# Cached-value pages laid as 64 lines of two tokens, two sequences on the partitions, one accumulator bank

**Profile.** The page is one execution under the profiler, slowest core; times in us unless marked ns, Lnnn a source line. Parts: engine busy times, 40 slices in busy tenths (PEclk is TensorE's granted clock), DMA queues, the critical chain, the costliest instruction groups (busy, mean ns, idle before and its releaser), DMA issues.

```text
span 2275.5 us, 32056 instructions
## 1 busy us (share of the span) xinstructions
PE 1696.9 (75%) x11231; PEld 718.6 (32%) x11231; DVE 1125.0 (49%) x2718; ACT 370.3 (16%) x791; POOL 1241.9 (55%) x1076
## 2 busy tenths in 40 slices
PE   8999898783788777789999877886666123337878
PEld 2455775440112443333334433331212000001212
DVE  2543698889404776481006676780000455550362
ACT  1222243310000122221223322210000000000000
POOL 0000074676777768566568788675233544554765
PEclk9999998896999978899999888898888555557999
DMA  5005495999999999999999999999999999999988
GB/s 227 23 21 185 127 370 194 334 346 362 375 404 382 355 393 399 395 371 398 399 398 391 398 399 400 399 373 368 402 401 401 409 404 404 404 392 368 363 332 330
DMA packets 258555, 784.77 MB, mean 345 GB/s; under 512 B 36593, under 2 KB 45450, under 8 KB 254938
## 3 DMA queue, kind: packets, MB, share of 16 engines
q0 software_dynamic: 150784, 547.43, 62.4%
q1 hardware_dynamic: 106442, 231.08, 27.1%
q10 hardware_dynamic: 1168, 4.23, 0.5%
HBM read 775.80 MB, written 6.81 MB: 344 GB/s over the span
## 4 chain that ended last, share of the span: by engine, by line
DMA 31%; PE 17%; SPq 16%; POOL 9%; issue 8%; DVE 6%; ACT 1%; POOLq 0%; DVEq 0%; ACTq 0%
DMA arena<-peer_v,idxT 16%; POOL arena L554 9%; DMA arena<-peer_u,eidx 9%; SPq L516 6%; PE ps L1955 5%; SPq L513 5%; SPq L511 4%; DMA arena<-vn_pool 4%; PE ps L2017 3%; DVE arena L1397 2%; PE ps L1882 2%; DMA arena<-kpe_pool 2%; PE ps L2003 1%; PE ps L1757 1%; PE ps L2177 1%
## 5 line engine op out<-in xcount | busy, mean ns | idle before, releaser
L554 POOL DMA_INDIRECT arena<-peer_u,eidx x512 | 675.1, 1319 | 603.0 <-PE ps L1871 276.8
L1397 DVE CUSTOM_DVE_ANT_0 arena<-arena 128x1024 f32<-128x1024 f32 x512 | 619.9, 1224 | 699.2 <-DMA arena<-peer_u,eidx 697.4
L554 POOL DMA_INDIRECT arena<-peer_v,idxT x512 | 513.6, 1003 | 396.1 <-PE ps L1955 295.4
L1955 PE MATMUL ps<-arena 128*32 128x512 f32 x2048 | 548.6, 642 | 104.7 <-DMA arena<-peer_v,idxT 101.5
L2017 PE MATMUL ps<-arena 128*128 128x512 f32 x512 | 294.0, 703 | 81.0 <-DMA arena<-kpe_pool 79.1
L2086 PE MATMUL ps<-arena 128*32 128x512 f32 x512 | 105.3, 894 | 266.3 <-DMA arena<-vn_pool 265.7
L917 ACT ACTIVATE arena<-ps 128x512 f32<-128x512 f32 x256 | 152.8, 597 | 518.4 <-PE ps L2017 518.3
L1955 PEld LDWEIGHTS ps<-arena 128*32 128x32 f32 x2048 | 104.0, 114 | 421.5 <-DMA arena<-peer_v,idxT 342.7
L1642 PE MATMUL ps<-arena 128*128 128x512 f32 (+3 forms) x400 | 171.4, 583 | 0.4 <-DVE arena L1055 0.4
L2017 PEld LDWEIGHTS ps<-arena 128*128 128x128 f32 x512 | 97.2, 211 | 207.5 <-issue 117.0
L2086 PEld LDWEIGHTS ps<-arena 128*32 128x32 f32 x512 | 13.2, 129 | 296.7 <-DMA arena<-vn_pool 147.1
(11 more groups left out here) (313 smaller groups left out, 1550.2 us busy)
## 6 DMA issues: line engine op xcount, KB each, us to landing
arena<-kt_pool SPq DMA_DIRECT2D x256, 320.0 KB
arena<-vn_pool SPq DMA_DIRECT2D x256, 320.0 KB
arena<-w_q SPq DMA_DIRECT2D x16, 1024.0 KB, 20.8
arena<-w_in SPq DMA_DIRECT2D x8, 1236.0 KB, 16.5
arena<-w_o SPq DMA_DIRECT2D x16, 512.0 KB, 6.5
arena<-w_q SPq DMA_DIRECT2D x4, 2048.0 KB, 11.3
arena<-peer_u,eidx POOLq DMA_INDIRECT x512
arena<-peer_v,idxT POOLq DMA_INDIRECT x512
```

The costliest lines, as they stand in the source:

```text
L554: pool.indirect_dma_start(ring[:, q % RING, :], None, table, bass.IndirectOffsetOnAxis(ap=index, axis=0)).then_inc(g[q % RING], 16)
L1397: V_.tensor_tensor_reduce(rows, rows, x, 1.0, 0.0, ALU.mult, ALU.add, acc[:, k:k + 1]).then_inc(u_used, 1)
L1955: return T_.matmul(ps[32 * j:32 * j + 32, i, :], W32[:, j, c, :], ring[:, q % RING, 512 * i:512 * i + 512], start=(c == 0), stop=(c == 31) ...
```

**Timings so far.**

| | us |
|---|---|
| time, median of 3 (2269.91 to 2276.41) | 2272.83 |
| the profiled execution | 2277.3 |
| span of its trace | 2275.5 |
| TensorE matmul busy | 1696.9 (75%) |
| GpSimd busy | 1241.9 (55%) |
| VectorE busy | 1125.0 (49%) |
| ScalarE busy | 370.3 (16%) |
| bytes moved by DMA | 784.77 MB, mean 345 GB/s |

**Task.**

```python
DEC_BATCH = 8; PAST_LEN = 4096; PAGE_SIZE = 128   # 32 pages of 128 tokens for each sequence
...
# cache_mla_latent (pages, 128, 128) and cache_fox_v (pages, 128, 8 heads, 64), read through page_table (8, 32)
p = jax.nn.softmax(s, axis=-1)
return jnp.einsum('bhqs,bshd->bqhd', p.astype(v.dtype), v)
```

**Change tried.** A page is now read as 64 lines of two neighbouring tokens (5,120 bytes) rather than 128 lines of one (2,560 bytes). A page of an even sequence goes to partitions 0 to 63, that of the next sequence to partitions 64 to 127 beside it, so a slot still holds four pages. The transposed probabilities (`pTd`) become block-diagonal: even and odd tokens are transposed apart, ScalarE copies each sequence's 16 rows to its own half of the partitions, and the rest is set to zero once. Sixteen matmuls take a tile of eight pages (two slots) after both slots have landed, and free both at their end; before, eight matmuls took one slot. The sums of all sequences stand in one bank each for values and latents, so VectorE's parity masks at the end go away.

```diff
@@ -140,7 +140,7 @@
         kbuf = part(32, KU * 4 * 640).rearrange("p (i j n) -> p i j n", i=KU, j=4)
         sqd = part(72, 1024).rearrange("p (i n) -> p i n", i=2)
         squares = [part(72, 512), part(74, 512), part(144, 512), part(146, 512)]
-        pTd = part(76, 256).rearrange("p (i n) -> p i n", i=2)
+        pTd = [part(k, 256).rearrange("p (t n) -> p t n", t=2) for k in (76, 31)]
         dcon = part(77, E_END)
         qpz = part(82.625, 64).rearrange("p (i m) -> p i m", i=2)
         wkd = part(83, 512)
@@ -172,7 +172,7 @@
         wvs = part(28, 512)
         xs2 = part(16, D)[0:BD, :]
         selT = part(68, D)[0:BD, :].rearrange("p (t m) -> p t m", t=BD)
-        oY = part(89, 512)
+        own_heads = part(89, 512)
         w8 = part(30, 64)
         pself = part(86, P)[0:BD, :]
         LG = part(168, PAST)
@@ -501,20 +501,32 @@
             sp.dma_start(prow, page_rows).then_inc(dec_in, 16)
             sp.wait_ge(const2_in, 16 * 4)
 
+            def load_values(n):
+
+                i, half, slot = (n - NU) // 2, n % 2, n % KU
+                sp.wait_ge(k_used, n - KU + 1)
+                for j in range(2):
+                    for par in range(2):
+                        e = i * 8 + par * 4 + 2 * half + j
+                        pg = sp.value_load(ptab[0:1, e:e + 1], min_val=0, max_val=vn_pool.shape[0] - 1)
+                        sp.dma_start(kbuf[64 * par:64 * par + 64, slot, 2 * j:2 * j + 2, :]
+                                     .rearrange("p t n -> p (t n)"), vn_pool[bass.ds(pg, 1), :, :]
+                                     .rearrange("a (p t) n -> p (a t n)", t=2)).then_inc(k_in[slot], 16)
+
             def load_unit(n):
-
+                if n >= NU:
+                    load_values(n)
+                    return
                 i, par, slot = n // 2 % NPG, n % 2, n % KU
                 if n >= KU:
                     sp.wait_ge(k_used, n - KU + 1)
                 for j in range(4):
                     e = i * 8 + par * 4 + j
                     pg = sp.value_load(ptab[0:1, e:e + 1], min_val=0, max_val=kt_pool.shape[0] - 1)
-                    src = kt_pool if n < NU else vn_pool
-                    sp.dma_start(kbuf[:, slot, j, :], src[bass.ds(pg, 1), :, :]
+                    sp.dma_start(kbuf[:, slot, j, :], kt_pool[bass.ds(pg, 1), :, :]
                                  .rearrange("a p n -> p (a n)")).then_inc(k_in[slot], 16)
-                    if n < NU:
-                        sp.dma_start(kpb[32 * j:32 * j + RP, slot, :], kpe_pool[bass.ds(pg, 1), :, :]
-                                     .rearrange("a p n -> p (a n)")).then_inc(k_in[slot], 16)
+                    sp.dma_start(kpb[32 * j:32 * j + RP, slot, :], kpe_pool[bass.ds(pg, 1), :, :]
+                                 .rearrange("a p n -> p (a n)")).then_inc(k_in[slot], 16)
 
             for n in range(NU + 2):
                 load_unit(n)
@@ -925,7 +937,12 @@
                     act.wait_ge(pd_ps, s + 2)
                     if s >= 2:
                         act.wait_ge(k_used, NU + 2 * s - 2)
-                    nc.scalar.activation(pTd[:, s % 2, :], ps[:, 2 + s % 2, 0:P], ACT.Copy).then_inc(pd_done, 1)
+                    for par in range(2):
+                        own = slice(16 * par, 16 * par + 16)
+                        last = nc.scalar.activation(
+                            pTd[s % 2][64 * par:64 * par + 64].rearrange("p t (j r) -> p (t j) r", j=4)[:, :, own],
+                            ps[0:64, 2 + s % 2, 0:2 * P].rearrange("p (x r) -> p x r", r=32)[:, :, own], ACT.Copy)
+                    last.then_inc(pd_done, 1)
 
             route_copies(1)
             gelu(0)
@@ -1444,6 +1461,9 @@
 
             def soften_1():
                 dve.wait_ge(chunk_done, NCH)
+                for i in range(2):
+                    V_.memset(pTd[i], 0.0)
+                V_.tensor_tensor(own_heads, dcon[:, E_VE:E_VE + 512], dcon[:, E_VE + 512:E_VE + 1024], ALU.add)
                 step(V_.tensor_tensor_reduce(SA, SA, LG, 1.0, -3e38, ALU.subtract, ALU.max, dsm[:, 38:39]))
                 step(V_.tensor_tensor(dsm[:, 38:39], dsm[:, 38:39], dsm[:, 37:38], ALU.add))
                 step(V_.tensor_tensor(dsm[:, 38:39], dsm[:, 38:39], dsm[:, 32:33], ALU.max))
@@ -1456,8 +1476,6 @@
                                  ALU.mult).then_inc(dq_done, 1)
                 step(V_.tensor_tensor(dsm[:, 39:40], dsm[:, 36:37], dsm[:, 35:36], ALU.add))
                 step(V_.reciprocal(dsm[:, 40:41], dsm[:, 39:40]))
-                V_.tensor_tensor(dsm[:, 41:42], dsm[:, 40:41], dcon[:, E_PAR:E_PAR + 1], ALU.mult)
-                step(V_.tensor_tensor(dsm[:, 42:43], dsm[:, 40:41], dcon[:, E_PAR + 1:E_PAR + 2], ALU.mult))
                 dve.wait_ge(pd_ps, 1)
                 V_.tensor_copy(pself, ps[0:BD, 2, 256:384]).then_inc(dq_done, 1)
 
@@ -1568,12 +1586,8 @@
             u_phase(3, {8: [lambda: add_y(2)], 16: [lambda: copy_idxT(3)], 32: [lambda: finish_gates(3)]})
 
             dve.wait_ge(k_used, 4 * NPG)
-            step(V_.scalar_tensor_tensor(oX, ps[:, 4, :], dsm[:, 41:42], dcon[:, E_VE:E_VE + 512], ALU.mult, ALU.mult))
-            step(V_.scalar_tensor_tensor(oY, ps[:, 5, :], dsm[:, 42:43], dcon[:, E_VE + 512:E_VE + 1024],
-                                         ALU.mult, ALU.mult))
-            V_.tensor_tensor(oX, oX, oY, ALU.add)
-            step(V_.tensor_scalar(oL, ps[:, 6, 0:P], dsm[:, 41:42], None, ALU.mult))
-            V_.scalar_tensor_tensor(oL, ps[:, 6, P:2 * P], dsm[:, 42:43], oL, ALU.mult, ALU.add).then_inc(oL_done, 1)
+            V_.scalar_tensor_tensor(oX, ps[:, 4, :], dsm[:, 40:41], own_heads, ALU.mult, ALU.mult)
+            V_.tensor_scalar(oL, ps[:, 6, 0:P], dsm[:, 40:41], None, ALU.mult).then_inc(oL_done, 1)
             dve.wait_ge(d_ps, 3)
             V_.tensor_copy(mxs[0:BD, 0:512], ps[0:BD, 3, :])
             V_.tensor_copy(mxs[0:BD, 512:1024], ps[0:BD, 2, :]).then_inc(dm_done, 1)
@@ -2061,7 +2075,9 @@
             def turn_probabilities(s):
                 if s >= 2:
                     pe.wait_ge(pd_done, s - 1)
-                T_.transpose(ps[:, 2 + s % 2, 0:P], SA[:, s * P:(s + 1) * P], ident).then_inc(pd_ps, 1)
+                for t in range(2):
+                    last = T_.transpose(ps[0:64, 2 + s % 2, t * P:(t + 1) * P], SA[:, s * P + t:(s + 1) * P:2], ident)
+                last.then_inc(pd_ps, 1)
 
             def open_values():
                 pe.wait_ge(dq_done, 3)
@@ -2069,33 +2085,33 @@
                 pe.wait_ge(dq_done, 4)
                 turn_probabilities(0)
                 pe.wait_ge(v_in, 48)
-                for k in range(2):
-                    T_.matmul(ps[:, 4 + k, :], pself, sqd[0:BD, 0, :], start=True, stop=False, skip_group_check=True)
-                T_.matmul(ps[:, 6, 0:2 * P], pself, sqd[0:BD, 1, 0:R].unsqueeze(1).to_broadcast([BD, 2, R]),
-                          start=True, stop=False, skip_group_check=True)
-
-            def value_unit(v):
-
-                s, par, slot = v // 2, v % 2, (NU + v) % KU
-                if par == 0:
-                    if s + 1 < NPG:
-                        turn_probabilities(s + 1)
-                    pe.wait_ge(pd_done, s + 1)
-                pe.wait_ge(k_in[slot], k_landed(NU + v))
-                for j in range(4):
-                    T_.matmul(ps[32 * j:32 * j + 32, 4 + par, :], pTd[:, s % 2, 32 * j:32 * j + 32],
-                              kbuf[:, slot, j, 0:512], start=False, stop=True,
-                              tile_position=(0, 32 * j), skip_group_check=True)
-                for j in range(4):
-                    last = T_.matmul(ps[32 * j:32 * j + 32, 6, par * P:(par + 1) * P],
-                                     pTd[:, s % 2, 32 * j:32 * j + 32], kbuf[:, slot, j, 512:640],
-                                     start=False, stop=True, tile_position=(0, 32 * j), skip_group_check=True)
-                last.then_inc(k_used, 1)
-
-            def value_units(tiles):
+                T_.matmul(ps[:, 4, :], pself, sqd[0:BD, 0, :], start=True, stop=False, skip_group_check=True)
+                T_.matmul(ps[:, 6, 0:P], pself, sqd[0:BD, 1, 0:R], start=True, stop=False, skip_group_check=True)
+
+            def value_tile(s):
+
+                if s + 1 < NPG:
+                    turn_probabilities(s + 1)
+                pe.wait_ge(pd_done, s + 1)
+                slots = [(NU + 2 * s + half) % KU for half in range(2)]
+                for half in range(2):
+                    pe.wait_ge(k_in[slots[half]], k_landed(NU + 2 * s + half))
+                for t in range(2):
+                    for j in range(4):
+                        T_.matmul(ps[32 * j:32 * j + 32, 4, :], pTd[s % 2][:, t, 32 * j:32 * j + 32],
+                                  kbuf[:, slots[j // 2], 2 * (j % 2) + t, 0:512], start=False, stop=True,
+                                  tile_position=(0, 32 * j), skip_group_check=True)
+                for t in range(2):
```

(15 more changed lines are left out.)

**Outcome.** Change in run time: +9.2%.

| | before | after |
|---|---|---|
| time, median, us | 2274.24 (10 runs, 2269.60 to 2295.09) | 2484.92 (10 runs, 2479.22 to 2497.35) |
| ratio, 95% interval | | 1.0916 (1.0879 to 1.0954) |
| span of the trace, us | 2275.5 | 2481.9 |

The changed kernel is 9.2% slower. Its page, in parts: the busy times, the 40 slices of the span (62 us each), and the DMA queues with packets, MB and share.

What follows compares the result with a forecast made beforehand. The DMA engines were taken to bound the value stretch, at about 400 GB/s. Up to 7 us saved on packets and up to 16 us lost to lone gathers roughly cancel, the saving a little larger: 2270 us, between 2255 and 2289.

Steps and rivals of the forecast that it cites:

- the bytes stay: In the 256 value loads, 32,768 packets of 2,560 bytes become 16,384 of 5,120, with the same bytes moved.
- a cost for each packet: In saturated DMA time, 6.6 ns for each packet, from a straight line through queues q1 and q0.
- The forecast of slower: Whole kernel: 2289 us if values end earlier and nothing is saved on packets; slower had chance 0.30.
- gathers left alone: After values end, 41 MB fewer move in company, at 351 GB/s instead of 405, costing 16 us.
- the second transpose: Between first and last value matmul: falls into slack, as TensorE is busy 50 of 190 us; end not moved.
- the second copy: Between first and last value matmul: falls into slack and does not move the end.
- VectorE's shorter ending: At the kernel's end: stands beside gathers of the last phase and does not move the end.
- The worry that two slots taken at once would starve the queue: In the value loads: taking two slots leaves eight pages on their way, which should keep the queue fed.
- fewer packets: In the value loads: 16,384 packets fewer save about 7 us of saturated DMA time, at most.
- values that would take 56% of the bytes: Beside gathers, queues served packet by packet give values 56% with 5,120-byte packets, so values end earlier.

**Why the prediction was wrong.**

**The main cause.** 2270 us was forecast, no change; 2484.92 us were measured. Each page went to one half of the partitions, and while such loads were in the queues the full DMA engines moved 264 GB/s where they had moved 404. The stretch from the first value matmul to the last gathered row of the fourth u phase grew from 471.1 to 675.8 us, 204.7 of the 206.4 us between the traces. Putting the same 64 lines on every second partition instead, which spreads one page over all of them, brought the kernel to 2269.39 us and 412 GB/s, with nothing else changed: the same stretch, with the same bytes (194.6 against 194.4 MB), took 483.5 us.

**The step that failed.** The prediction counted packets and bytes, said "the bytes stay", and took the rate of about 400 GB/s in the profile of the kernel before as a property of the DMA engines that only a cost for each packet could move. The destination stood in the diff (`64 * par:64 * par + 64`) and was priced at nothing. In that stretch of the kernel before, every value load, weight load and gather went to all 128 partitions, so the 400 GB/s were the rate of that case alone, and nothing in that profile spoke for another. The forecast of slower, 2289 us by gathers left alone, was also of another kind and a thirteenth of the size (16 against 211 us).

**What the loss looks like in numbers.** Suppose that the partitions are filled through 16 equal ways, that a gather uses all 16 and a value load of the change only the 8 of its half. The busiest way then carries rate x (gathers' part / 16 + values' part / 8). In the changed kernel values were 30.08 of 57.97 MB: 264 x (0.481 / 16 + 0.519 / 8) = 25.1 GB/s. With pieces of 2,560 bytes on half of the partitions, where values were 38.4% of the bytes: 288 x (0.616 / 16 + 0.384 / 8) = 24.9 GB/s. In the kernel before, where all use 16: 404 / 16 = 25.3 GB/s. Three different mixtures give nearly one number, so the loss has the size that half of the ways, each at its limit, would have. This is an account that fits, not a counter that was read, and no run shows that the ways are also what sets the 404. It would account for the gathers as well, whose packets went from 146 to 226 ns, if an engine whose value packet waits holds its gather packets back; that too is argued, not shown.

The Trainium skill, "SBUF — State Buffer", section "Door 1: The DMA port swizzle", states that partitions 0 to 63 reach only 8 of the 16 ports by which a DMA reaches the memory, at about 27.2 GB/s each. These runs agree in size: 24.9 to 25.3 GB/s for a sixteenth, by the sum above, in a mixture with gathers. The same page of the Trainium skill, section "Can I just issue two DMAs to hit both halves?", says that two loads to the two halves do not add up; here too, loads to the lower and the upper half followed each other in the queue by turns, and the rate stayed at 264 GB/s.

**What held: the compute side is off the path.** The prediction put the second transpose, the second copy, the tiles of eight pages and VectorE's shorter ending at nothing. With the whole change but the loads of before the kernel took 2275.29 us, ratio 1.0006 (0.9984 to 1.0027). The worry that two slots taken at once would starve the queue fell with the same run: SyncE waited 169.2 us for free slots in place of 38.4, and the rate stayed at 404 GB/s.

**What held: packets cost something, and queues share by packets.** The prediction gave fewer packets at most 7 us, and set against it up to 16 us for values that would take 56% of the bytes and leave gathers alone. With lines of 5,120 bytes on all 128 partitions, in the kernel before, values took 55%, ended 96 us earlier (1945 against 2041 us), and the kernel took 2267.40 us, ratio 0.9963 (0.9940 to 0.9986). The rate with company rose from 404 to 412 GB/s, and gathers alone then went at 358, near the 351 that the prediction had taken from the last phase. Over the whole stretch the two nearly cancel: 403 GB/s against 401 before, and 402 with the page on every second partition, where the kernel took 2269.39 us, ratio 0.9985 (0.9970 to 0.9999).

What the prediction left out is that weights wait in SyncE's queue behind the values. As values end early, nine weight loads leave the last phase, which takes 219.1 us with the long lines in place of 235.2, and make the stretch before it 8.8 us longer. So the 2270 us come close to what the change takes without the loads to halves, but that the sum hits it within a microsecond is in part luck.

**What stays open.** Whether the limit lies in the number of ways that a load reaches or in pairs of engines that write to the same one was not separated; both ask for the same layout. A kernel with the page on every second partition and the probabilities laid out to match was not run: its cost in copies is unknown. The 2269.39 us, 0.15% under the kernel before, were measured with the probabilities still laid out for halves, so they only show what such loads would take.

**What to carry to other kernels.**

When a kernel is bound by DMA, look in a change not only for bytes and packets but for which partitions each load reaches: 64 adjoining ones cost a third of the rate here, and took the other queue's gathers along. A layout that needs only 64 lines should be spread over every second partition, where it cost nothing here. Read the GB/s beside the DMA share: a share of 1.03 stood beside 404 and beside 264 GB/s, and only the second number showed the loss.

**What the runs showed of the hardware that was not expected.**

- A load to one half of the partitions slows unrelated packets of another queue: a gather packet to 128 partitions took 146 ns beside full loads, 226 ns beside half loads, and 146 ns again with 64 lines on every second partition.
- The rate follows the load in the queue within some ten microseconds: 268, 390 and 264 GB/s in one trace, before, during and after seven weight loads to all partitions.
- Two busy queues are served nearly packet for packet, whatever the packets' sizes and whether the stage is slow or fast: 12,265 to 12,259 packets with lines of 2,560 bytes on all partitions, 5,520 to 5,519 with lines of 5,120, and 8,748 to 8,747 in the slow stage with pieces of 2,560 bytes on half of them. With loads of 64 long lines it was within 4%: 7,634 to 7,341 in the changed kernel, 6,998 to 6,816 on every second partition. Longer lines are thus a way to give one queue more of the DMA engines, which is not always wanted.
